# A trunk step with gathered experts: dots spread over the latent mixing, sums laid later, modulation in four column groups

## The chip, the cores and the metric

One core of one Trainium2 chip runs the whole program. The metric is device time of one execution in microseconds (us). The kernel before takes 3267.99 us, the median of 3 runs (3265.26 to 3273.81).

## The reference, cut to what matters

Two trunk layers with shared shapes are applied to 128 context tokens and to 256 latent tokens, in float32, with a model width of 1024. In each layer the latent tokens also read 128 cached context tokens.

```python
def trunk_layer(x, cond, p, lambda_init, cache):
    sh1, sc1, g1, sh2, sc2, g2 = jnp.split(jax.nn.silu(cond) @ p['w_mod'] + p['b_mod'], 6, axis=-1)
    mix, ctx_tensors = token_mixing(modulate(x, sh1, sc1), p, lambda_init, cache)
    x = layer_norm_affine(DEEPNORM_ALPHA * x + g1[:, None] * mix, p['ln1_g'], p['ln1_b'])
    ffn = peer_ffn(modulate(x, sh2, sc2), p['peer_w_q'], p['peer_subkeys'], p['peer_u'], p['peer_v'])
    x = layer_norm_affine(DEEPNORM_ALPHA * x + g2[:, None] * ffn, p['ln2_g'], p['ln2_b'])

def peer_ffn(h, w_q, subkeys, u_tab, v_tab):
    ...
    half_s, half_i = lax.top_k(s, PEER_TOPK)
    ...
    experts = (i1 * PEER_N_KEYS + i2)            # 8 heads x 16 = 128 experts a token
    gates = jax.nn.softmax(best_s, axis=-1)
    ...
        act = jax.nn.gelu(jnp.einsum('td,tkd->tk', xt, jnp.take(u_tab, e, axis=0)), approximate=False) * g
        return jnp.einsum('tk,tkd->td', act, jnp.take(v_tab, e, axis=0))
```

`token_mixing` is one wide projection, four mixers (a spatial gating unit, a latent attention B, a neighbourhood attention C and a differential attention D), sigmoid gates of four branches and an output projection. `peer_ffn` is the costly part in bytes: each of the 128 tokens of a tile chooses 128 of 16384 experts, and the rows of both tables that it chose are read, 1024 float32 each. Six tiles (three in each layer) times 256 rows for each of 128 tokens are 805 MB.

## The kernel before, in words

**Stages and tiles.** `STAGES` has four stages: context of layer 0 (m = 0, one tile of 128 tokens), latents of layer 0 (m = 1, two tiles), context of layer 1 (m = 2), latents of layer 1 (m = 3). The six expert tiles are numbered in that order: 0, then 1 and 2, then 3, then 4 and 5. `stage_items` writes a stage as a list of small items, and `work()` joins the four lists into `WORK`. Kinds that matter here: `mod` (one of the 12 products of 512 columns of the modulation for a layer, L821), `modt` (its turn into columns), `macc` (a product's half by VectorE), `hT` (transposed modulated rows), `proj` (a projection piece, L859), `gate` (L870), `norms` (the norms of the projected pieces, on VectorE and ScalarE), `s` and `pt` and `o` and `ot` (scores, turned probabilities, outputs and turned outputs of an attention head), `br` (branches, L895), `mix` (the output projection, L1011), `ln1`, `h2T` and `h2`, `pq` (the queries of the expert choice, L1029), `ps` (their scores against the keys), `topk` (pieces of the choice, on VectorE, in groups of heads, eight groups a tile).

**Orders.** Every engine walks the same list `PROGRAM` (L391) and does its own part of each item; between engines there are semaphores. `schedule()` (L328) inserts the experts' items into `WORK`. `cost()` (L254) gives each work item a weight, `part()` (L318) finds the place at which a share of a stretch's weight is reached, and `deal()` (L262) spreads a list of items evenly by weight over a stretch. `beside()` puts sum steps of one tile between dots of another.

**An expert tile.** `u` is a dot: GpSimd asks for 128 rows of the first table, one for each token, by an indirect DMA (L1750, 0.524 MB), and VectorE multiplies them with the tokens' rows and sums (L1298). `gm`, `xw` and `zf` make the gated weights and turn them into diagonal stationary blocks `z`. `v` is a sum step: four asks of rows of the second table, then eight matmuls with 32 stationary columns each, in four column groups, that add four rows' shares in PSUM (L780); a tile has 32 steps (in `V_STEPS`). `fg`, `fin` and `fl` finish a tile. `ASKS` (L394) is the order in which GpSimd asks: the order of `u` and `v` in `PROGRAM`. Rows land in 21 cells (`row_cells`, L402): 11 in a buffer of its own (`ring`), and 10 in room that the mixing needs at other times (in `work`); all asks of tiles 0 and 3 (`TIGHT`), which run beside the mixing of the latents, use 11. An ask waits until its cell's last user is done. `experts` holds the chosen numbers of every tile.

**What stands where before.** The dots of a context tile (0 or 3) are dealt over the first half, by cost, of the latents' mixing, its 32 sum steps and its finish over the second half and the first two of the eight groups of the next choice; the dots of the next tile (1 or 4) start with the second group of its choice and go to the end of the stretch; its sums stand beside the dots of the tile after (2 or 5).

**Modulation.** In `mod` the 1024-long condition vectors (two of them, `silu` as 128 x 8 x 2) are stationary: eight matmuls with two stationary columns each, all into the same two rows of PSUM; then `modt` transposes. For layer 0 and j = 4 to 9 `mod_by_vector` is true: VectorE multiplies and adds the weight slots instead (`mod_products`, L1376 to 1389, 16 passes a product), and `modt` sums over partitions with a column of ones. These products lie between the projection pieces of the context.

**Evacuations.** Items that write PSUM take one of six banks in turn; `evacuator()` (L433) says whether ScalarE ("a") or VectorE ("v") copies the bank out: `o` and half of `pq` and `h2` are VectorE's. The weights of the mixing come in slots of 512 KB that SP asks for, six slots deep (17 at the head).

Of the kernel before, what the change touches and what calls it, by code (L numbers as in the profile page):

```python
# [8 lines left out]
I32 = mybir.dt.int32  # L9
# [36 lines left out]
K_ID, K_MA, K_IO, K_C16, K_S16, K_C32, K_S32, K_EPS, K_ON, K_W = 0, 128, 384, 400, 432, 464, 528, 592, 593, 594  # L46
# [121 lines left out]
def mod_by_vector(l, j):  # L168
    return l == 0 and 4 <= j < 10


def mod_items(l, parts):

    out, parts = [], list(parts)
    for n, j in enumerate(parts):
        if mod_by_vector(l, j):
            out += [("macc", mod_stage(l), j, k, l) for k in range(2)] + [modt(l, j)]
        else:
            out += [("mod", mod_stage(l), j, l)] + ([modt(l, parts[n - 1])] if n else [])
    return out if mod_by_vector(l, parts[-1]) else out + [modt(l, parts[-1])]  # L180


def stage_items(m):
# [8 lines left out]
    for j in range(7):  # L192
        out += [("proj", m, j, i) for i in range(T)]
        if m in CONTEXT:

            out += ([modt(l, 3 + j)] if j else [])
            if j < 6:
                out += [("macc", m, 4 + j, k, l) for k in range(2)] if mod_by_vector(l, 4 + j) else [("mod", m, 4 + j, l)]
# [129 lines left out]
def schedule():  # L328
# [11 lines left out]
    for m in CONTEXT:  # L340
# [3 lines left out]
        half = part(first, chosen, 0.5)  # L344
        dots = dots_of(n)
        if m:
            set_(finish_items(n - 1), PLACE[("begin", 3)])
        lay(dots[8 * (m > 0):], first, half)
        set_(turn(n), half + 2)
        last = PLACE[("topk", m + 1, 0, 2, 0)]  # L350
        lay(sums_list(n, True), half + 3, last)
        if m == 0:
            one, two = dots_of(1), dots_of(2)
            lay(one, PLACE[("topk", 1, 0, 1, 2)], PLACE[("begin", 2)])
# [3 lines left out]
            lay(two[:6] + turn(1) + beside(two[6:], sums_of(1), 6) + finish_items(1), b, middle)  # L358
# [11 lines left out]
def sums_list(n, finish):  # L370
    return flat(sums_of(n)) + (finish_items(n) if finish else [])
# [46 lines left out]
for _x in WORK:  # L418
# [4 lines left out]
    elif _x[0] == "ln1":  # L423
# [5 lines left out]
FIXED_BY = {"proj": "a", "gate": "a", "sgu": "v", "mq": "v", "kv": "a", "mqt": "v", "mkt": "a", "pt": "a", "ot": "a",  # L429
            "gb": "a", "o": "v", "br": "v", "mix": "v", "fg": "a", "fl": "v", "xi": "v", "xw": "a"}  # L430


def evacuator(x):  # L433
    kind = x[0]
    if kind in ("hT", "h2T", "h2", "ps"):
        return "av"[x[3] % 2]
    if kind == "pq":
        return "av"[x[2] % 2]
    if kind in ("mod", "modt"):
# [9 lines left out]
NO_PSUM = ("begin", "macc", "norms", "outs", "ln1_rows", "ln1", "topk", "u", "gm", "zf", "v", "fin")  # L449
# [13 lines left out]
D_HEADS = [x for x in ROWS if heads_of(x[0])[x[1]][1] == "D" and x[2] == 0]  # L463
C_HEADS = [x for x in ROWS if heads_of(x[0])[x[1]][1] == "C" and x[0] in LATENT]
# [3 lines left out]
for _x in WORK:  # L468
# [3 lines left out]
    elif _x[0] == "macc":  # L472
        SLOTS += [("mod", _m, _x[4], _x[2], 2 * _x[3] + q) for q in range(2)]
# [1377 lines left out]
```

## Time and profile before

| what | value |
| --- | --- |
| median of 3 runs | 3267.99 us |
| the profiled execution | 3269.04 us |
| its span | 3267.2 us |
| TensorE busy | 1955.7 us, 60% |
| VectorE busy | 1771.5 us, 54% |
| ScalarE busy | 375.9 us, 12% |
| GpSimd busy | 1694.6 us, 52% |
| DMA | 1070.98 MB, 328 GB/s over the span, 805.40 MB of them asked by GpSimd |
| chain that ended last | TensorE 38%, VectorE 23%, GpSimd 14%, DMA 13%, issue 12% |

The mean granted clock of TensorE is 0.781 of full speed. No engine is busy for most of the span, so the span has to be cut in stretches. Those used below, in us from its start:

- **A**, 0 to 147: modulation and context projections of layer 0
- **B**, 147 to 352: context mixing to the query scores
- **C**, 352 to 571: choice for tile 0, the rest of the latents' projections, their norms
- **D**, 571 to 948: latent mixing, first scores to the query scores
- **E**, 948 to 1240: choice for tiles 1 and 2, with the dots of tile 1
- **F**, 1240 to 1890: context stage of layer 1 beside sums of tile 1, dots and sums of tile 2
- **G**, 1890 to 1950: a short stretch with the first dots of tile 3
- **H**, 1950 to 2097: projections and norms of the latents in layer 1
- **I**, 2097 to 2484: latent mixing in layer 1
- **J**, 2484 to 2780: choice for tiles 4 and 5, with the dots of tile 4
- **K**, 2780 to the end: sums of tile 4, dots and sums of tile 5, finish

### The profile page before, as it was taken

The page shows a single profiled execution, that of the slowest core. Times are in us where ns is not written, and L with a number is a line of the kernel's source. Part 1 is how long each engine was busy: PE and PEld are TensorE (multiplying, and loading weights), DVE is VectorE, ACT ScalarE, POOL GpSimd, SP SyncE. Part 2 cuts the span into 40 slices and gives each one's busy share as a digit, 9 for nine tenths or more (in the row PEclk, how much of TensorE's full clock was granted, in tenths as well). Part 3 has the DMA queues.
Part 4 walks back from the last instruction along what each step waited for, and adds up shares of the span by engine and source line. Part 5 has one row for each costly group of instructions (what it writes and reads, how often), then busy time and mean ns, then how long its engine had stood idle before and what let it go on. Part 6 is the DMA issues. An engine that isn't in the chain of part 4 may idle for free.

```text
span 3267.2 us, 29211 instructions
## 1 busy us (share of the span) xinstructions
PE 1955.7 (60%) x9808; PEld 1122.2 (34%) x9808; DVE 1771.5 (54%) x4513; ACT 375.9 (12%) x914; POOL 1694.6 (52%) x1540
## 2 busy tenths in 40 slices
PE   7899732989870007656679539698986000233465
PEld 3586511757450002214455114565654000000111
DVE  4532599732339995344531475973125999544400
ACT  1121001221010001011111001232101000000000
POOL 0000376533338666556645627663335766777775
PEclk9889965899995558877889869888998555566677
DMA  8756697878779779999999949896888877999998
GB/s 325 295 182 223 234 377 264 319 264 316 278 259 339 266 262 381 420 418 419 419 419 419 419 178 405 328 362 243 318 292 290 294 260 261 349 420 419 417 419 340
DMA packets 296212, 1070.98 MB, mean 328 GB/s; under 512 B 33537, under 2 KB 36353, under 8 KB 295297
## 3 DMA queue, kind: packets, MB, share of 16 engines
q0 software_dynamic: 221184, 805.40, 65.3%
q1 hardware_dynamic: 71712, 253.16, 20.3%
q10 hardware_dynamic: 3168, 10.55, 0.8%
q8 instruction: 81, 1.33, 0.2%
q14 instruction: 67, 0.54, 0.0%
HBM read 1065.67 MB, written 3.31 MB: 327 GB/s over the span
## 4 chain that ended last, share of the span: by engine, by line
PE 38%; DVE 23%; POOL 14%; DMA 13%; issue 12%; ACT 1%; SPq 0%; DVEq 0%; ACTq 0%; POOLq 0%
PE psum L870 8%; POOL ring L1750 8%; DMA ring<-in_peer_v,v_experts 7%; POOL work L1750 6%; PE psum L780 6%; PE psum L859 5%; DVE ring L1298 5%; PE psum L1029 5%; DMA work<-in_peer_v,v_experts 4%; PE psum L895 3%; PE psum L1011 3%; DVE work L1298 2%; PE psum L821 2%; PE psum L972 1%; DVE work L1477 1%
## 5 line engine op out<-in xcount | busy, mean ns | idle before, releaser
L1750 POOL DMA_INDIRECT ring<-in_peer_u,experts x520 | 640.9, 1233 | 731.9 <-DVE experts L1529 374.1
L1750 POOL DMA_INDIRECT ring<-in_peer_v,v_experts x520 | 512.6, 986 | 542.4 <-PE psum L780 393.9
L780 PE MATMUL psum<-ring,z 128*32 128x512 f32 x2080 | 377.5, 762 | 228.6 <-DMA ring<-in_peer_v,v_experts 175.8
L1298 DVE CUSTOM_DVE_ANT_0 ring<-ring,work 128x1024 f32<-128x1024 f32 x264 | 320.1, 1226 | 143.7 <-DMA ring<-in_peer_u,experts 138.9
L1298 DVE CUSTOM_DVE_ANT_0 work<-work 128x1024 f32<-128x1024 f32 x248 | 299.9, 1225 | 153.2 <-DMA work<-in_peer_u,experts 149.7
L1750 POOL DMA_INDIRECT work<-in_peer_u,experts x248 | 291.3, 1174 | 168.1 <-issue 61.7
L1044 PE MATMUL psum<-consts,work 128*128 128x128 f32 x6 | 2.7, 447 | 626.7 <-DVE experts L1529 626.7
L780 PE MATMUL psum<-work,z 128*32 128x512 f32 x992 | 234.4, 872 | 207.7 <-DMA work<-in_peer_v,v_experts 133.6
L1298 DVE CUSTOM_DVE_ANT_0 ring<-ring,h2a 128x1024 f32<-128x1024 f32 x256 | 305.0, 1223 | 63.3 <-DMA ring<-in_peer_u,experts 61.2
L870 PE MATMUL psum<-work,wring 128*128 128x256 f32 (+1 forms) x1760 | 328.1, 346 | 0.0
L870 PEld LDWEIGHTS psum<-work,wring 128*128 128x128 f32 x1760 | 287.5, 199 | 50.9 <-issue 22.7
L1750 POOL DMA_INDIRECT work<-in_peer_v,v_experts x248 | 249.6, 1006 | 106.9 <-issue 70.2
L780 PEld LDWEIGHTS psum<-ring,z 128*32 128x32 f32 x2080 | 75.8, 127 | 430.7 <-issue 428.7
L1044 PEld LDWEIGHTS psum<-consts,work 128*128 128x128 f32 x6 | 1.1, 182 | 629.6 <-issue 629.6
L859 PE MATMUL psum<-wring,work 128*128 128x512 f32 (+1 forms) x504 | 195.3, 548 | 4.5 <-DVE work L1365 4.0
L1692 DVE SCALAR_TENSOR_TENSOR work<-work,psum 128x256 f32<-128x256 f32 (+1 forms) x128 | 44.6, 352 | 244.1 <-PE psum L895 232.0
L780 PEld LDWEIGHTS psum<-work,z 128*32 128x32 f32 x992 | 44.9, 137 | 335.4 <-issue 334.9
L1029 PE MATMUL psum<-work,wring 128*128 128x256 f32 (+1 forms) x864 | 154.7, 339 | 0.0
L1029 PEld LDWEIGHTS psum<-work,wring 128*128 128x128 f32 x864 | 136.0, 191 | 25.9 <-issue 13.4
L859 PEld LDWEIGHTS psum<-wring,work 128*128 128x128 f32 x504 | 92.8, 196 | 107.1 <-issue 101.7
L821 PE MATMUL psum<-wring,silu 128*2 128x512 f32 x248 | 118.0, 625 | 18.0 <-DMA wring<-in_wpack 17.5
L1715 DVE COPY work<-psum 128x128 f32<-128x128 f32 (+1 forms) x32 | 11.5, 358 | 207.5 <-PE psum L1029 207.5
(202 smaller groups left out, 2553.6 us busy)
## 6 DMA issues: line engine op xcount, KB each, us to landing
wring<-in_wpack SPq DMA_DIRECT2D x370, 512.0 KB, 7.1
ring<-in_wpack SPq DMA_DIRECT2D x98, 512.0 KB, 5.9
ring<-in_peer_u,experts POOLq DMA_INDIRECT x520, 6.4
ring<-in_peer_v,v_experts POOLq DMA_INDIRECT x520, 8.0
work<-in_rows ACTq DMA_DIRECT2D x4, 1024.0 KB, 8.0
work<-in_peer_u,experts POOLq DMA_INDIRECT x248, 6.2
work<-in_peer_v,v_experts POOLq DMA_INDIRECT x248, 9.0
wring<-in_wpack SPq DMA_DIRECT2D x16, 160.0 KB, 5.7
```

The lines of the kernel that those rows point to most:

```text
L780: last = nc.tensor.matmul(psum[QUARTER * c:QUARTER * (c + 1), 6 + q, :], z[:, at:at + QUARTER], row(("v", n, o))[:, 512 * q:512 * (q + 1)] ...
L821: last = nc.tensor.matmul(out[0:2, :], silu[:, kk, :], w[:, k, :], start=(kk == 0), stop=(kk == KD - 1))
L859: last = nc.tensor.matmul(outb[i][:, 0:width], v.hT[:, kk, i * P:(i + 1) * P], w[:, k, 0:width], start=(kk == 0), stop=(kk == KD - 1))
L870: last = nc.tensor.matmul(out[:, 0:N], w[:, k, :], v.hT[:, k, :], start=(k == 0), stop=(k == KD - 1))
L895: last = nc.tensor.matmul(out[:, 0:N], w[:, k, c:c + P], v.outT[b][:, k, :], start=(k == 0), stop=(k == BRANCH_K[b] - 1))
L972: nc.tensor.matmul(out[:, 0:nk], q, k, start=True, stop=True).then_inc(psum_full, 1)
L1011: last = nc.tensor.matmul(outb[i], v.merged[:, kk, i * P:(i + 1) * P], w[:, k, :], start=(kk == 0), stop=(kk == KD - 1))
L1029: last = nc.tensor.matmul(out[:, 0:N], w[:, k, :], v.hT[:, k, :], start=(k == 0), stop=(k == KD - 1))
L1298: nc.vector.tensor_tensor_reduce(row(key), row(key), h2_of(t), 1.0, 0.0, ALU.mult, ALU.add, dots[:, k:k + 1]).then_inc(dots_ready, 1)
L1477: step(nc.vector.match_replace(src(c), vals(c)[:, 0:8], src(c), LOWEST))
L1692: ins = nc.vector.scalar_tensor_tensor(out=dst, in0=v.sg[:, n % 4, :], scalar=1.0, in1=bank(it)[:, 0:N], op0=ALU.add, op1=ALU.mult)
L1750: pool.indirect_dma_start(row(key), None, a["peer_" + what], bass.IndirectOffsetOnAxis(ap=index, axis=0)).then_inc(got[ROW_CELL[key]], 16)
```

## The change

1. **Modulation.** `silu` is padded from 2 to `QUARTER` = 32 columns (the other 30 are zero), and the eight matmuls of a product go to four column groups of 32 (`c = QUARTER * (kk % 4)`), two in each. ScalarE copies all 128 rows, and `modt` is a matmul with two columns `sum_up` that add the groups. All products go this way; `mod_by_vector`, `macc` and `mod_products` are gone, and with them the VectorE copies of `mod`.
2. **Schedule.** The dots of a context tile are dealt up to 0.88 of the stretch (0.5 before). Ten of its 32 sum steps follow before the choice, ten lie under the first two groups of the choice, and the last twelve are put beside the dots of the next tile, with the finish. The dots of tiles 1 and 4 start with them, after the second group. In the stretch behind, only names change and what follows from the new costs.
3. **Costs.** `mod` 5 instead of 7, `topk` 1 a piece instead of 12 / `HEAD_GROUPS`; `deal` and `part` use them.
4. **Cells.** The number of cells changes at a tile's first dot and not by the ask's own tile, so that the late sums of tiles 0 and 3 that lie beside dots of tiles 1 and 4 use 21 cells.
5. **`experts`** holds two tiles (even and odd) instead of all.
6. **Evacuations.** All of `o`, `pq` and `h2` are ScalarE's. `o` of the heads that are not D multiplies with the reciprocal sum in the copy, so it waits for `sums_turned`, a new semaphore that VectorE's reciprocal raises.

```diff
@@ cost
-    return {"mod": 7, "modt": 1, "macc": 6, "hT": 1, "proj": 7, "norms": 12 * T, "gate": 1.8 * T, "sgu": 1, "tt": 1,
+    return {"mod": 5, "modt": 1, "hT": 1, "proj": 7, "norms": 12 * T, "gate": 1.8 * T, "sgu": 1, "tt": 1,
...
-            "mix": 7, "ln1": 9, "h2T": 2, "h2": 1, "pq": 1.8 * T, "ps": 1, "topk": 12 / HEAD_GROUPS}.get(x[0], 0)
+            "mix": 7, "ln1": 9, "h2T": 2, "h2": 1, "pq": 1.8 * T, "ps": 1, "topk": 1}.get(x[0], 0)
@@ schedule
         chosen = PLACE[("topk", m + 1, 0, 0, 0)]
-        half = part(first, chosen, 0.5)
-        dots = dots_of(n)
+        late = part(first, chosen, 0.88)
+        dots, sums, next_dots = dots_of(n), sums_of(n), dots_of(n + 1)
         if m:
             set_(finish_items(n - 1), PLACE[("begin", 3)])
-        lay(dots[8 * (m > 0):], first, half)
-        set_(turn(n), half + 2)
-        last = PLACE[("topk", m + 1, 0, 2, 0)]
-        lay(sums_list(n, True), half + 3, last)
+        lay(dots[8 * (m > 0):], first, late)
+        set_(turn(n), late + 2)
+        lay(flat(sums[:10]), late + 3, chosen)
+        two = PLACE[("topk", m + 1, 0, 2, 0)]
+        lay(flat(sums[10:20]), chosen, two)
+        lay(beside(next_dots, sums[20:], 6) + finish_items(n), two, PLACE[("begin", 2)] if m == 0 else end)
         if m == 0:
-            one, two = dots_of(1), dots_of(2)
-            lay(one, PLACE[("topk", 1, 0, 1, 2)], PLACE[("begin", 2)])
+            dots = dots_of(2)
...
-            lay(two[:6] + turn(1) + beside(two[6:], sums_of(1), 6) + finish_items(1), b, middle)
+            lay(dots[:6] + turn(1) + beside(dots[6:], sums_of(1), 6) + finish_items(1), b, middle)
...
         else:
-            lay(dots_of(4), PLACE[("topk", 3, 0, 1, 2)], end)
-            five = dots_of(5)
-            set_(five[:6] + turn(4) + beside(five[6:], sums_of(4), 6) + finish_items(4), end)
+            dots = dots_of(5)
+            set_(dots[:6] + turn(4) + beside(dots[6:], sums_of(4), 6) + finish_items(4), end)
@@ row_cells
+    room = RINGS
     for at, key in enumerate(ASKS):
-        c = min(range(RINGS if key[1] in TIGHT else CELLS), key=lambda i: when[i])
+        if key[0] == "u":
+            room = RINGS if key[1] in TIGHT else CELLS
+        c = min(range(room), key=lambda i: when[i])
@@ FIXED_BY and evacuator
-            "gb": "a", "o": "v", "br": "v", "mix": "v", "fg": "a", "fl": "v", "xi": "v", "xw": "a"}
+            "gb": "a", "o": "a", "pq": "a", "h2": "a", "br": "v", "mix": "v", "fg": "a", "fl": "v", "xi": "v", "xw": "a"}
@@ TensorE: mod and modt
-                                last = nc.tensor.matmul(out[0:2, :], silu[:, kk, :], w[:, k, :], start=(kk == 0), stop=(kk == KD - 1))
+                                c = QUARTER * (kk % 4)
+                                last = nc.tensor.matmul(out[c:c + QUARTER, :], silu[:, kk, :], w[:, k, :], start=(kk < 4), stop=(kk >= 4))
...
+                            last = nc.tensor.matmul(out[:, 2 * n:2 * n + 2], v.modacc[:, j % 2, n * P:(n + 1) * P], sum_up, start=True, stop=True)
@@ ScalarE
-                        taken(nc.scalar.copy(v.modacc[0:2, it[2] % 2, :], bank(it)[0:2, :]))
+                        taken(nc.scalar.copy(v.modacc[:, it[2] % 2, :], bank(it)))
...
+                    elif kind == "o":
...
+                            act.wait_ge(sums_turned, SOFT_NO[(m, w)])
+                            taken(nc.scalar.activation(v.proj[:, i, c:c + 64], bank(it)[:, 0:64], ACT.Copy, scale=stat[:, 112 + r:113 + r]))
...
+                    elif kind == "pq":
@@ VectorE
-                def mod_products(m, j, half, l):
...
+                        if what != "D":
+                            nc.vector.reciprocal(rr, rr).then_inc(sums_turned, 1)
+                            continue
```

## Rows read from the trace of the kernel before

**Rows 1.** Busy us (x instructions) of TensorE, its loads, VectorE, ScalarE, GpSimd; clock, DMA, GB/s

```profile
0.00:147.00 147.00, 119.70 (x344) 57.52 (x344) 77.34 (x145) 18.10 (x30) 0.20 (x4) 0.88 0.77 301
147.00:352.00 205.00, 193.65 (x1238) 157.70 (x1239) 54.41 (x201) 41.85 (x124) 0.00 (x0) 0.95 0.57 198
352.00:571.00 219.00, 85.76 (x289) 48.84 (x287) 201.03 (x549) 25.17 (x52) 138.52 (x106) 0.69 0.86 320
571.00:948.00 377.00, 350.75 (x1805) 243.44 (x1805) 137.21 (x353) 70.06 (x173) 148.89 (x146) 0.95 0.82 293
948.00:1240.00 292.00, 17.03 (x106) 7.96 (x103) 279.35 (x782) 16.12 (x25) 192.72 (x153) 0.53 0.81 280
1240.00:1890.00 650.00, 468.05 (x2566) 222.72 (x2568) 250.74 (x618) 77.58 (x227) 388.48 (x376) 0.85 1.03 418
...
2097.00:2484.00 387.00, 355.07 (x1782) 244.40 (x1785) 157.57 (x384) 71.25 (x174) 170.15 (x161) 0.93 0.82 302
2484.00:2780.00 296.00, 19.59 (x126) 8.80 (x118) 281.27 (x789) 15.98 (x25) 197.09 (x158) 0.54 0.83 282
2780.00:3267.00 487.00, 212.67 (x1122) 52.30 (x1122) 169.26 (x285) 8.96 (x29) 353.23 (x364) 0.68 0.98 395
```

**Rows 2.** Timeline of A, TensorE and VectorE: start us, us, operation (x matmuls)

```profile
34.08 7.03 PE L821 MATMUL psum<-ring,silu 128*2 128x512 f32 x16
...
44.84 1.98 PE L859 MATMUL psum<-ring,work 128*128 128x512 f32 x4 [1.46 <-DVE work L1365]
...
51.81 7.03 PE L859 MATMUL psum<-ring,work 128*128 128x512 f32 x16
...
134.21 9.36 DVE L1384 SCALAR_TENSOR_TENSOR work<-ring,silu,work 128x512 f32<-128x512 f32 x14
```

**Rows 3.** Timeline of TensorE in D: one sum step (16 records)

```profile
710.99 1.92 PE L780 MATMUL psum<-ring,z 128*32 128x512 f32 x16
```

**Rows 4.** Windows of the dots' line L1298: VectorE busy (x records), clock, DMA, GB/s

```profile
352.00:517.70 165.70, 90.53 (x150) 0.71 0.92 342
536.00:571.30 35.30, 24.76 (x42) 0.69 0.80 283
```

**Rows 5.** Timeline of VectorE: two dots back to back

```profile
537.20 1.22 DVE L1298 CUSTOM_DVE_ANT_0 ring<-ring,h2a 128x1024 f32<-128x1024 f32 x1
...
538.34 1.22 DVE L1298 CUSTOM_DVE_ANT_0 ring<-ring,h2a 128x1024 f32<-128x1024 f32 x1
```

**Rows 6.** Windows of the sum steps' line L780: TensorE, loads, clock, DMA, GB/s

```profile
571.00:813.00 242.00, 32.27 (x256) 6.86 (x256) 0.94 0.84 302
2097.00:2346.00 249.00, 32.51 (x240) 6.72 (x240) 0.92 0.86 321
```

**Rows 7.** Timeline of TensorE: last sum steps after mix, first queries

```profile
842.73 3.64 PE L780 MATMUL psum<-ring,z 128*32 128x512 f32 x32
...
868.45 3.62 PE L1029 MATMUL psum<-work,wring 128*128 128x256 f32 x16
```

**Rows 8.** Window of the densest part of D, columns as in rows 1

```profile
571.00:630.00 59.00, 55.70 (x247) 43.29 (x247) 50.54 (x117) 17.28 (x46) 40.41 (x32) 0.85 0.93 345
```

**Rows 9.** Windows of the asks' line L1750: GpSimd busy (x asks), clock, DMA, GB/s

```profile
970.50:1200.70 230.20, 162.09 (x128) 0.51 0.84 290
1200.70:1871.50 670.80, 404.12 (x384) 0.83 1.01 408
2739.60:3267.00 527.40, 379.95 (x384) 0.66 0.96 385
```

**Rows 10.** Single asks on GpSimd's timeline, then groups of asks in 978:1200 and 2800:3090

```profile
2487.83 0.93 POOL L1750 DMA_INDIRECT ring<-in_peer_v,v_experts  x1 [0.30 <-issue]
...
2788.81 1.99 POOL L1750 DMA_INDIRECT work<-in_peer_u,experts  x1 [0.30 <-issue]
...
L1750 POOL DMA_INDIRECT ring<-in_peer_u,experts x66 | 85.0, 1288 | 33.6 <-DVE dots L1298 18.7 <-issue 14.9
...
L1750 POOL DMA_INDIRECT ring<-in_peer_u,experts x59 | 55.3, 937 | 18.0 <-issue 18.0
```

More of the change, by code:

```diff
@@ L175, in mod_items @@
     for n, j in enumerate(parts):
[L176 to L180, printed above, removed]
+        out += [("mod", mod_stage(l), j, l)] + ([modt(l, parts[n - 1])] if n else [])
+    return out + [modt(l, parts[-1])]
 def stage_items(m):
@@ L197, in stage_items @@
             if j < 6:
-                out += [("macc", m, 4 + j, k, l) for k in range(2)] if mod_by_vector(l, 4 + j) else [("mod", m, 4 + j, l)]
+                out += [("mod", m, 4 + j, l)]
     out += [("norms", m)] + gates_first(m)
@@ L505 @@
 for _s in SLOTS:
-    if _s[0] in ("in", "out") or _s[0] == "mod" and not mod_by_vector(_s[2], _s[3]):
+    if _s[0] in ("in", "out", "mod"):
         if _s[-1] < 3:
@@ L666, in build @@
         ident = consts[:, K_ID:K_ID + P]
-        ones = consts[:, K_ON:K_ON + 1]
+        sum_up = consts[:, K_SU:K_SU + 2]
         VIEW = [Views(work, M_WORDS, len(tiles), 0 if m else HEAD_BASE) for m, (_, tiles) in enumerate(STAGES)]
@@ L738, in _ @@
                             sp.wait_ge(part_used, PART_NO[before])
-                        elif before[0] == "mod" and mod_by_vector(before[2], before[3]):
-                            sp.wait_ge(macc_ready, before[3] - 3)
                         else:
@@ L825, in _ @@
                         out = room(it)
-                        by_vector_ = mod_by_vector(it[3], j)
-                        if not by_vector_:
-                            evacuated(pe, ("mod", m, j, it[3]))
-                        else:
-                            pe.wait_ge(macc_ready, j - 3)
-                        for n in range(4):
-                            if not by_vector_:
-                                last = nc.tensor.transpose(out[:, 2 * n:2 * n + 2], v.modacc[0:2, j % 2, n * P:(n + 1) * P], ident[0:2, 0:2])
-                            else:
-                                for c in range(2):
-                                    last = nc.tensor.matmul(out[:, 2 * n + c:2 * n + c + 1], v.modacc[:, c, n * P:(n + 1) * P],
-                                                            ones, start=True, stop=True)
+                        evacuated(pe, ("mod", m, j, it[3]))
+                        for n in range(4):
+                            last = nc.tensor.matmul(out[:, 2 * n:2 * n + 2], v.modacc[:, j % 2, n * P:(n + 1) * P], sum_up, start=True, stop=True)
                         last.then_inc(psum_full, 1)
@@ L1231, in _ @@
                         square_roots(1, 1.0)
-                    elif kind == "h2" and it[3] == 0:
+                    elif kind == "h2":
+                        q = it[3]
                         full(act, it)
-                        taken(nc.scalar.copy(h2_of(tiles[it[2]])[:, 0:512], bank(it)))
-                    elif kind == "pq" and it[2] % 2 == 0:
+                        taken(nc.scalar.copy(h2_of(tiles[it[2]])[:, 512 * q:512 * (q + 1)], bank(it)))
+                    elif kind == "o":
+                        w = it[2]
+                        i, what, h = heads_of(m)[w]
+                        r = LOCAL[(m, w, 0)]
+                        full(act, it)
+                        if w == 0 and m not in LATENT:
+                            act.wait_ge(stored, 16 * 6 * (l + 1))
+                        if what == "D":
+                            taken(nc.scalar.copy(v.proj[:, i, OUT_D + P * h:OUT_D + P * (h + 1)], bank(it)[:, 0:P]))
+                        else:
+                            c = (OUT_B if what == "B" else OUT_C) + 64 * h
+                            act.wait_ge(sums_turned, SOFT_NO[(m, w)])
+                            taken(nc.scalar.activation(v.proj[:, i, c:c + 64], bank(it)[:, 0:64], ACT.Copy, scale=stat[:, 112 + r:113 + r]))
+                    elif kind == "pq":
                         full(act, it)
```

102 lines of the change are left out of this document (25 added, 77 removed).

## The prediction

> **What bounds the kernel now.** I read the stages first [rows 1]: one execution is a string of stages with different limits. Read the busy columns, the clock and the GB/s of each row together. A is not full on any engine. B, D and I are TensorE's (92 to 94% busy, clock 0.93 to 0.95). C, E and J are VectorE's (92 to 96% busy, while TensorE has 39%, 6% and 7% and its clock falls to 0.69 to 0.54). F and K are the gathers': 418 and 395 GB/s, TensorE 72% and 44% busy. H begins as TensorE's and ends as VectorE's. So work that leaves D or I saves TensorE time, dots that leave C save VectorE time, gathers put into E or J are free only as far as GpSimd can issue them there, and nothing that only trims TensorE or ScalarE in F or K counts.
>
> **Part 1, modulation in column groups (A).** Now a product j is eight 128x512 matmuls on two columns, 7.03 us, and for j = 4 to 9 it is 16 VectorE passes (the 14 accumulating ones 9.36 us) with TensorE waiting between its projection pieces of 7.03 us each [rows 2]. The new product has the shape of an expert-sum step, 32 stationary columns in four column groups, eight matmuls: 1.92 us [rows 3]. The four first products ended at 41.1 (34.08 + 7.03). They now end when their 16 weight slots are there: from about 10 us (41.1 less four times 7.7, with the turns) at 1.25 us a slot (0.524 MB at F's 418 GB/s), near 30, so the projections start at 34.5 in place of 44.8 (the L859 pieces follow the last product by 3.7 now). From there TensorE has eight pieces of 7.0 (six of the context, two of the latents), a narrow one of some 4, transposes 3, six products 11.5, six turned sums about 7: 82, and the gates start near 118 instead of 147: **-27**. Bounds: -43 if only the slots pace it (60 of 1.25 from 30), -19 if pieces run at A's mean clock of 0.88. ScalarE's copies of 128x512 take the place of VectorE's and stay beside the next piece. The products of layer 1 lie in F and give nothing.
>
> **Part 2, fewer dots in C and H.** The planner deals 132 items (128 dots, 4 products of gates) over a cost. Before: 0.5 x 606.2 / 132 = 2.30 an item; norms of the latents stand at cost 177.4, their first scores at 226.4: 78 and 99 items before them. After (a choice piece costs 1 instead of 3, a modulation 5): 0.88 x 518.2 / 132 = 3.45; the places stand at 89.4 and 138.4: 26 and 40. The trace agrees with the first count: 75 dots ahead of the norms, 21 behind them (two records a dot) [rows 4]. Back to back a dot holds VectorE 1.15 us [rows 5]. Before the norms 50 dots go: -57, and with a third as many gathers wanted at once about 8 us of the waits at the first dots; behind them 7 dots: -8. **C: -73** (bounds -50, if TensorE's mods and gates of C, waiting on ScalarE's in-order queue, end last, to -80). In H the same sum for layer 1 (124 items) moves 75 to 42 before the scores, but the 20 ahead of the norms lie beside TensorE's projections and are free; 13 behind them count: **-15** (0 to -17).
>
> **Part 3, D and I.** In D 16 sum steps take 32.3 us of the stretch where TensorE has no gap, in I 15 take 32.5 [rows 6]; one more stands between the two halves of mix. The new list keeps ten steps, all at the end, a step or two more than stand there now. TensorE: -31 and -29. Five steps that go were free: between mix and the queries, TensorE waits for VectorE's norms, 842.7 to 868.5 [rows 7]. Into just that stretch about nine of the late dots fall (items 121 to 130): +10 each. The other 50 meet a VectorE 36% busy in D [rows 1]; in the densest part of D now (571 to 630) it is 86% busy and TensorE still 94% [rows 8], so I charge 5 us for the D heads, whose weights VectorE makes. The evacuations of o, pq and h2 go to ScalarE, 19% busy in D: nothing, their cover is the next matmul; without it each would add its copy of about 0.4 us. **D -16, I -14** (bounds: -31 with the dots hidden; all 59 moved dots exposed, below).
>
> **Part 4, the price: E with F, J with K.** The asks (one indirect gather of 128 rows, 0.524 MB) go out in list order, so counts of L1750 tell tiles: tile 1's dots are asked from 970.5 to 1200.7, then comes F's list; tile 5's begins at 2739.6 [rows 9]. An undisturbed ask takes 0.94 and 0.30 between: 1.24 us. Beside dots in E they take 1.28 (with the gap 1.58), back to back with dots 1.99 (2.29) [rows 10]. Now E has 128 asks. After it has 33 more first (steps 10 to 19, less what 11 cells hold ahead): 41 to 52 us, so the dots, which VectorE reaches after two groups of choice (8 groups and 128 dots make 292: 30 us), wait some 18 us; then 128 + 48 asks behind them. I take 1.41 an ask, the middle between 1.24 and 1.58, since a starved VectorE disturbs less. F's list then starts 46 + 176 x 1.41 = 294 us after E's start, now 1200.7 - 948 = 253: +41. Ends: 11 (1.24) and 71 (1.58). Part comes back: F's 384 asks now run at 408 GB/s, the first ones slow beside dots; I give back 12 of the 18 us that 418 would. **E and F +29**. J and K likewise: 2739.6 - 2484 = 256, +38; K's 384 asks take 527 us to the end, some 24 of it the last landing and the finish; 384 x 1.24 is 476, and I give back 18 of the 27: **+20**. VectorE, with about 250 us left for those dots, no longer bounds E by itself. In F the sums of tile 2 move ahead of the choice; F is bound by bytes, and VectorE now waits for tile 3's rows there anyway: 0. K's list is unchanged. B: 0, or 5 either way.
>
> **Sum.** -27 - 73 - 16 + 29 - 15 - 14 + 20 = -96. The profiled execution took 3269.0 (span 3267.2 and 1.8 around it), 1 us over the median of 3268.0: 3269 - 96 = 3173, and 7 for turns that I cannot see (the sums' finish now stands at the end of E and J): **3180 us**.
>
> **Rivals.** (a) *Asks are not slowed.* If dots spread among gathers leave asks at 1.24, F's list starts 11 us late, paid back in F; part 4 is nothing: 3130. For it: in K, with as many dots per us, asks are near 0.94 all along [rows 10]. Against: in E VectorE runs choice pieces between dots, at no fixed phase. The Trainium skill (SBUF — State Buffer, Who interferes with whom) points this way: an instruction with two SBUF inputs meets only GpSimd's reads, and descriptor making is thought to need the write side; the trace's 1.28 and 1.99 speak against it here. Chance 0.24. (b) *GpSimd becomes the bound of E and J*, and the kernel is slower: if rows come late in bunches, VectorE runs back-to-back dots and holds asks at more than 1.58. The savings elsewhere are 145; the list starts cost 2 x (46 + 176c - 254) - 30, which eats them at c = 1.68. At c = 1.8: 188, so 3312. For it: 1.58 is already near; against: 2.29 stands only where no choice piece lies between. Chance 0.16. (c) *D and I become VectorE's.* Every moved dot delays TensorE by 1.15: 59 in D, 49 in I, 124 for the 30 that I charge: 3180 + 94 = 3274, no change. Against: the densest part of D. Chance 0.08. (d) *Column groups do not run side by side* for the modulation: ten products at 7.03 take back some 35: 3215. Against: rows 3 have the same shape. Chance 0.04. The forecast itself has 0.48.
>
> **Numbers.** Faster: the forecast, (a) and (d), 0.76; same (within 0.3%, about what a measurement of this kernel can tell from no change): (c), 0.08; slower: (b), 0.16. The range goes from 3115, (a) with the better bound of A, to 3285, the forecast with 1.58 an ask (3240), (c) and a little; it leaves out most of (b).
>
> **What would show it.** In the changed profile: gates of the context near 118 with no VectorE multiplications ahead of them; the norms of the latents some 95 us earlier, the scores 100; D at some 360 us, with TensorE's waits on VectorE between mix and the queries grown by 10; E at 310 to 325 instead of 292, with VectorE waiting for rows near its third choice group and asks between 0.94 and 1.28 there; F and K as many us as now, less 10 to 20. It is wrong if the norms come less than 70 us early (ScalarE or TensorE then bounds C), if D does not shrink (c), if E stays at 292 (a), or if it passes 360 (b).

## The result and the profile after

The changed kernel takes 3245.32 us (median of 5 runs, 3239.39 to 3248.33) against 3269.11 us for the kernel before (5 runs): a ratio of 0.9922, 95% interval 0.9905 to 0.9938. It is faster by 24 us, where 89 were forecast; 3245 lies inside the range, but the gain is about a quarter of the forecast one. The profiled execution has a span of 3243.5 us, against 3267.2.

These are the windows of the changed kernel at its own stage borders; columns as in [rows 1]. In order they are A, B, C, D, then E up to the first ask for tile 2, the list of tile 2 (F), I, J up to the first ask for tile 5, and K.

```profile
0.00:120.00 120.00, 102.01 (x407) 45.88 (x407) 14.29 (x45) 23.02 (x40) 0.20 (x4) 0.96 0.94 367
120.00:323.00 203.00, 191.27 (x1237) 155.47 (x1237) 47.99 (x180) 48.37 (x146) 0.00 (x0) 0.96 0.58 202
323.00:464.00 141.00, 84.28 (x299) 51.21 (x297) 132.98 (x431) 21.21 (x48) 58.38 (x49) 0.72 0.77 287
464.00:829.00 365.00, 316.70 (x1489) 240.71 (x1493) 190.91 (x431) 80.81 (x204) 137.50 (x125) 0.90 0.77 273
829.00:1155.00 326.00, 69.08 (x361) 14.45 (x365) 262.15 (x748) 13.33 (x22) 256.70 (x211) 0.60 0.93 340
1155.00:1828.00 673.00, 433.88 (x2618) 231.16 (x2610) 252.63 (x602) 86.03 (x252) 394.60 (x384) 0.80 1.02 407
...
2042.00:2405.00 363.00, 313.18 (x1489) 237.90 (x1493) 179.25 (x411) 80.97 (x204) 123.37 (x115) 0.91 0.73 256
...
2405.00:2721.00 316.00, 71.62 (x361) 14.51 (x357) 261.83 (x748) 13.33 (x22) 250.24 (x210) 0.59 0.95 348
2721.00:3243.00 522.00, 218.96 (x1187) 58.07 (x1178) 190.09 (x326) 14.62 (x37) 378.40 (x384) 0.68 0.99 392
```

Set beside [rows 1] and [rows 9], with the prediction's terms (us). E runs here from the query scores to the first ask of F's list, 948 to 1200.7 before; J likewise, 2484 to 2739.6.

| stage | before | after | measured | forecast |
| --- | --- | --- | --- | --- |
| A | 147 | 120 | -27 | -27 |
| B | 205 | 203 | -2 | 0 |
| C | 219 | 141 | -78 | -73 |
| D | 377 | 365 | -12 | -16 |
| E | 253 | 326 | +73 | +41 |
| F | 671 | 673 | +3 | -12 |
| G and H | 225 | 214 | -11 | -15 |
| I | 387 | 363 | -24 | -14 |
| J | 256 | 316 | +60 | +38 |
| K | 527 | 522 | -5 | -18 |
| sum | | | -23 | -96 |

All that the change was to win is there, and a little more: A, C, D, H and I give 152 us where 145 were forecast. The price is 133 us in E and J, where 79 were forecast, and F and K, from which 30 were to come back, gave 2. Those are the two things to settle.

For E, these are GpSimd's groups in the changed kernel, 876.4 to 1153.8, which is the list of tile 1 (128 asks for dots and 48 for sums):

```profile
L1698 POOL DMA_INDIRECT ring<-in_peer_u,experts x68 | 86.8, 1276 | 20.7 <-issue 20.1 <-PE psum L766 0.6
L1698 POOL DMA_INDIRECT work<-in_peer_u,experts x60 | 73.3, 1222 | 18.3 <-issue 18.0 <-PE psum L766 0.3
L1698 POOL DMA_INDIRECT work<-in_peer_v,v_experts x28 | 38.5, 1376 | 8.5 <-issue 8.5
L1698 POOL DMA_INDIRECT ring<-in_peer_v,v_experts x20 | 26.2, 1309 | 6.1 <-issue 6.1
```

Before, asks of this line waited here for dots and for the choice, as the second group of the kernel before, 970.5 to 1200, shows beside the first in [rows 10]:

```profile
L1750 POOL DMA_INDIRECT work<-in_peer_u,experts x62 | 77.1, 1244 | 49.1 <-DVE dots L1298 17.8 <-DVE experts L1529 16.2 <-issue 15.1
```

Now nearly every gap is "issue", 0.3 us an ask, and the engine goes from one ask to the next. E belongs to GpSimd. The asks for sums, 0.94 us undisturbed, take 1.31 to 1.38 here. GpSimd's timeline shows the same on single asks, and behind them stand the dots that VectorE ran at that time:

```profile
882.70 0.93 POOL L1698 DMA_INDIRECT work<-in_peer_u,experts  x1 [0.30 <-issue]
883.93 1.27 POOL L1698 DMA_INDIRECT work<-in_peer_v,v_experts  x1 [0.30 <-issue]
885.51 0.94 POOL L1698 DMA_INDIRECT work<-in_peer_v,v_experts  x1 [0.30 <-issue]
886.76 1.97 POOL L1698 DMA_INDIRECT work<-in_peer_v,v_experts  x1 [0.30 <-issue]
...
883.17 1.23 DVE L1291 CUSTOM_DVE_ANT_0 work<-work 128x1024 f32<-128x1024 f32 x1 [16.63 <-DMA work<-in_peer_u,experts]
...
885.50 1.27 DVE L1291 CUSTOM_DVE_ANT_0 work<-work 128x1024 f32<-128x1024 f32 x1
...
886.70 1.21 DVE L1291 CUSTOM_DVE_ANT_0 work<-work 128x1024 f32<-128x1024 f32 x1
```

The times say more than the mean. The ask of 886.76 starts 0.06 us after a dot that ends at 887.91, and ends at 888.73, 0.82 behind that dot; the ask of 883.93 likewise ends 0.80 behind its dot. Of the 176 asks of this list, 72 start while a dot has between 0.44 and 1.17 us to go. Every one of them ends 0.81 us (0.80 to 0.82) after that dot and takes 1.72 us on the mean. The 52 that start while no dot runs take 0.94. Of the 45 that start in the last 0.2 us of a dot, 40 take under 1.0, and the 7 that start within 0.03 us of a dot's start (as at 885.51) take 0.94. So what an ask costs here depends on where in a dot it starts.

For F and K, the DMA line of the two pages tells what the table can't. The line of before, and then that of after:

```profile
GB/s 325 295 182 223 234 377 264 319 264 316 278 259 339 266 262 381 420 418 419 419 419 419 419 178 405 328 362 243 318 292 290 294 260 261 349 420 419 417 419 340
```

```profile
GB/s 394 293 194 167 351 221 283 218 280 293 389 320 334 328 377 409 409 410 409 409 406 409 405 172 253 272 223 272 203 362 367 332 336 355 388 409 410 409 409 331
```

Where bytes bind (slices 17 to 23 and 36 to 39) the ceiling is 409 now and was 419, for the same transfers.

### The profile page after: what moved, and what is told of

Same layout as the page of the kernel before. It is cut to its first block, busy times and chain, and to the rows that moved or that the text cites. A ratio compares the mean times of both kernels' runs of the same rounds, so it can differ in the third digit from the quotient of the medians.

```text
span 3243.5 us, 29284 instructions
## 1 busy us (share of the span) xinstructions
PE 1944.1 (60%) x9928; PEld 1130.3 (35%) x9928; DVE 1671.4 (52%) x4303; ACT 410.1 (13%) x1029; POOL 1675.7 (52%) x1540
## 4 chain that ended last, share of the span: by engine, by line
PE 35%; POOL 26%; DMA 19%; DVE 11%; issue 9%; ACT 1%; SPq 0%; POOLq 0%; DVEq 0%; ACTq 0%
POOL ring L1698 13%; POOL work L1698 13%; DMA ring<-in_peer_v,v_experts 10%; PE psum L848 9%; PE psum L837 6%; DMA work<-in_peer_v,v_experts 5%; PE psum L766 5%; PE psum L1007 4%; PE psum L873 3%; DVE ring L1291 3%; PE psum L989 2%; PE psum L950 1%; DMA work<-in_peer_u,experts 1%; PE psum L974 1%; DMA wring<-in_wpack 1%
## 5 line engine op out<-in xcount | busy, mean ns | idle before, releaser
L1698 POOL DMA_INDIRECT ring<-in_peer_u,experts x528 | 616.7, 1168 | 1017.5 <-DVE dots L1291 475.0
L766 PE MATMUL psum<-ring,z 128*32 128x512 f32 x1872 | 404.1, 827 | 509.2 <-DMA ring<-in_peer_v,v_experts 377.8
L1698 POOL DMA_INDIRECT ring<-in_peer_v,v_experts x468 | 472.5, 1010 | 296.2 <-PE psum L766 136.1
L766 PE MATMUL psum<-work,z 128*32 128x512 f32 x1200 | 290.3, 889 | 464.7 <-DMA work<-in_peer_v,v_experts 355.3
L1291 DVE CUSTOM_DVE_ANT_0 work<-work 128x1024 f32<-128x1024 f32 x240 | 290.5, 1225 | 253.7 <-DMA work<-in_peer_u,experts 249.7
L1698 POOL DMA_INDIRECT work<-in_peer_v,v_experts x300 | 315.1, 1050 | 122.8 <-issue 88.1
L848 PE MATMUL psum<-work,wring 128*128 128x256 f32 (+1 forms) x1760 | 324.9, 345 | 0.0
L1698 POOL DMA_INDIRECT work<-in_peer_u,experts x240 | 271.1, 1130 | 103.9 <-issue 70.7
L848 PEld LDWEIGHTS psum<-work,wring 128*128 128x128 f32 x1760 | 287.6, 198 | 40.6 <-issue 8.2
L766 PEld LDWEIGHTS psum<-work,z 128*32 128x32 f32 x1200 | 55.9, 141 | 608.4 <-issue 607.7
L1007 PE MATMUL psum<-work,wring 128*128 128x256 f32 (+1 forms) x864 | 157.2, 341 | 0.0
L1007 PEld LDWEIGHTS psum<-work,wring 128*128 128x128 f32 x864 | 136.3, 192 | 30.8 <-issue 18.4
L873 PE MATMUL psum<-work,wring 128*128 128x256 f32 (+1 forms) x560 | 119.1, 365 | 2.3 <-ACT work L1197 2.2
L873 PEld LDWEIGHTS psum<-work,wring 128*128 128x128 f32 x560 | 97.0, 210 | 28.4 <-issue 10.0
```

The lines of the kernel that those rows point to most:

```text
L766: last = nc.tensor.matmul(psum[QUARTER * c:QUARTER * (c + 1), 6 + q, :], z[:, at:at + QUARTER], row(("v", n, o))[:, 512 * q:512 * (q + 1)] ...
L848: last = nc.tensor.matmul(out[:, 0:N], w[:, k, :], v.hT[:, k, :], start=(k == 0), stop=(k == KD - 1))
L873: last = nc.tensor.matmul(out[:, 0:N], w[:, k, c:c + P], v.outT[b][:, k, :], start=(k == 0), stop=(k == BRANCH_K[b] - 1))
L1007: last = nc.tensor.matmul(out[:, 0:N], w[:, k, :], v.hT[:, k, :], start=(k == 0), stop=(k == KD - 1))
L1291: nc.vector.tensor_tensor_reduce(row(key), row(key), h2_of(t), 1.0, 0.0, ALU.mult, ALU.add, dots[:, k:k + 1]).then_inc(dots_ready, 1)
L1698: pool.indirect_dma_start(row(key), None, a["peer_" + what], bass.IndirectOffsetOnAxis(ap=index, axis=0)).then_inc(got[ROW_CELL[key]], 16)
```

## The experiments

**The kernel before once more**, unchanged, to see whether 419 belongs to the kernel.

> The kernel before once more, for a profile taken beside those of the next three kernels. Theory: in the changed kernel the two stretches that are bound by gathered bytes moved 409 GB/s where the kernel before moved 418 to 419, and this belongs to the change; then this run shows 418 to 419 again, and its 384 asks of the first such stretch take 669 us. Rival: the rate varies from run to run whatever the kernel; then it may show 409 here, and the same 384 asks take some 680 us or more.

It took 3272.25 us and moved 419 again, in a window of its tile 2 sums (columns as in [rows 1]); from its first ask for tile 2 to its first for tile 3, 1200.0 to 1870.2, it took 670 us, where it was 671 by the same measure. The ceiling belongs to the kernel.

```profile
1642.50:1869.00 226.50, 172.40 (x1177) 95.22 (x1175) 69.29 (x225) 26.02 (x66) 123.85 (x128) 0.89 1.03 419
```

**The old schedule in the changed kernel.**

```diff
-            ... "topk": 1}.get(x[0], 0)
+            ... "topk": 12 / HEAD_GROUPS}.get(x[0], 0)
...
-        late = part(first, chosen, 0.88)
+        half = part(first, chosen, 0.5)
... (the rest of schedule() as before)
```

> The changed kernel with the schedule and the choice's cost of before (modulation in column groups and the moved evacuations stay). Theory (what the new schedule wins in the choice and mixing stretches, about 78 + 11 and 11 + 24 us, it gives back under the choice of the next tiles, +73 and +60, because GpSimd asks there at 1.58 us apiece): the gates start near 120, the first part of the latents' stage takes 219 us as before, the tile 1 stretch is back at 253 us from the query scores to the next list, and the total is 3240, within 10 of the changed kernel. Rival (the schedule is worth its 70 to 100 us and another part of the change costs them): 3310 or more.

3273.64 us, ratio 1.0011 (0.9999 to 1.0022). The stages came out as expected: gates at 118, C 216, and E, the third row below, 255. But the total is not 3240: without the schedule the rest of the change is worth nothing. The 29 us of A (147 to 118) are spent again in F and K, the rows of 688 and 540 us (671 and 527 before).

```profile
0.00:118.00 118.00, 101.18 (x405) 45.09 (x405) 14.29 (x45) 22.76 (x39) 0.20 (x4) 0.97 0.95 372
322.00:538.00 216.00, 81.20 (x297) 51.19 (x296) 197.99 (x544) 25.12 (x51) 132.07 (x104) 0.68 0.86 320
919.00:1174.00 255.00, 15.52 (x119) 8.12 (x117) 242.02 (x685) 15.60 (x23) 168.21 (x135) 0.54 0.83 283
1174.00:1862.00 688.00, 432.67 (x2558) 224.26 (x2558) 282.57 (x699) 86.02 (x251) 403.48 (x384) 0.80 1.01 397
...
2727.00:3267.00 540.00, 210.54 (x1123) 52.85 (x1123) 209.42 (x388) 10.70 (x32) 386.86 (x384) 0.65 0.97 376
```

So the lower ceiling comes with some part other than the schedule. Modulation and evacuations do nothing in K. What the next runs test is where things lie: `silu` grew from 64 to 1024 bytes a partition, `experts` shrank from 1536 to 1024, and the buffers allocated behind them moved. Within 256 bytes it is `silu` alone that moves them, since the 512 bytes of `experts` are two times 256. The program's addresses show it: before, `work` and `ring`, into which rows are gathered, start at a multiple of 256 bytes and the weight ring at 128 beyond one; in the changed kernel all of them start 64 bytes off a multiple of 128 (192 and 64 within 256).

**Sixteen unused words ahead of the weight ring**, which bring the three buffers of the changed kernel back to the old places within 256 bytes; and the same 16 words in the kernel before, which put its buffers 64 bytes off.

```diff
+        sb("pad", 16)
         wring = sb("wring", W_RING * W_SLOT)
```

> The changed kernel with 16 unused words (64 bytes a partition) set ahead of the weight ring, so that the rows' and slots' buffers start at the same place within 256 bytes as in the kernel before (work and ring at 0, weight ring at 128; in the changed kernel 192 and 64). Theory (a 4096-byte packet that lands 64 bytes off takes 162 to 163 ns in place of 159, which costs the byte-bound stretches 17 and 13 us): packets at 159, 418 to 419 GB/s in those stretches, 25 to 40 us less than the changed kernel, 3205 to 3220. Rival (the lower rate comes from other parts of the change, such as ScalarE's evacuations or the wider condition tile): 409 GB/s stays and the time is 3240 to 3250.

> The kernel before with the same 16 words, which puts its buffers 64 bytes off (work and ring at 64, weight ring at 192 within 256 bytes). Theory: 409 GB/s and packets at 162 to 163 ns, 25 to 40 us slower than before, 3295 to 3310. Rival: 419 GB/s and 3270.

With them the changed kernel takes 3221.95 us, ratio 0.9848 (0.9826 to 0.9869), 23 us less than without; the kernel before takes 3297.07, ratio 1.0083 (1.0067 to 1.0098), 26 us more. The second came as expected; of the first, 25 to 40 us and 3205 to 3220 were expected, so it fell just short. Both ways the ceiling follows the place. First the changed kernel with the words, the list of tile 2 and a stretch of tile 5's sums; then the kernel before with them, the same two stretches.

```profile
1150.00:1808.00 658.00, 435.69 (x2618) 232.43 (x2610) 251.93 (x599) 85.93 (x252) 397.46 (x386) 0.81 1.02 417
...
3040.00:3190.00 150.00, 86.52 (x533) 23.31 (x529) 7.57 (x14) 4.66 (x13) 113.13 (x122) 0.78 1.03 419
```

```profile
1201.00:1886.00 685.00, 468.11 (x2510) 221.47 (x2510) 289.49 (x721) 79.66 (x230) 412.15 (x384) 0.81 1.01 399
...
3112.00:3262.00 150.00, 83.33 (x521) 22.73 (x513) 7.50 (x14) 4.66 (x13) 113.27 (x121) 0.81 1.03 409
```

F is 658 us with the words, 673 without. K hardly moved, 522 to 521, though its ceiling rose as well; the row of K with the words is

```profile
2699.00:3220.00 521.00, 221.31 (x1187) 58.42 (x1179) 189.76 (x326) 14.64 (x37) 379.71 (x385) 0.66 0.98 393
```

Its 384 asks go out back to back, the gaps nearly all "issue", 0.3 us: 380 us of asks and 117 of gaps, 497 us of the 521, or 1.29 an ask. In K it is GpSimd that leaves little for the ceiling to give back. The kernel before, whose asks in K also wait 12 us for dots, lost 14 us in F and 11 in K by the words.

The packet records of the trace give the size of it: the time of a 4096-byte packet on GpSimd's queue while tile 2's sums run, and the start of `ring` within 256 bytes.

```
kernel              ring at   mean ns   median ns   GB/s
before                    0     159.3         159    419
changed                 192     163.4         161    408
changed, 16 words         0     160.0         159    416
changed, 8 words        224     163.2         162    409
before, 16 words         64     163.4         162    409
```

In tile 5's sums, where next to no weights are moved, the gathers' packets alone show it: 159.2 ns before and 163.1 in the changed kernel. Over a whole run the median packet of this queue takes 159 ns in each of the five, so the place costs time only where bytes bind.

**Eight words instead of sixteen**, which put the buffers 32 bytes off a multiple of 128.

> The changed kernel with 8 unused words (32 bytes) instead of 16, which puts the rows' buffers 32 bytes short of a multiple of 128 bytes (224 within 256), the weight ring at 96. It asks which places are dear. If only multiples of 128 bytes are cheap: 409 GB/s or less in the byte-bound stretches, 3240 to 3260. If the place 64 is the dear one alone: 419 GB/s and 3215 to 3225.

3251.32 us in a single execution and 409 GB/s: the dear place is not 64 alone, 32 off is as dear. The weights of the kernel before land 128 beyond a multiple of 256, and their packets in the same stretch take 159.4 ns as well (163.5 at 64 in the changed kernel), which speaks for 128 being enough; no run put the gathered rows there. Other offsets were not tried.

**Dots up to 0.75 of the stretch, 20 sum steps before the choice, 6 under its first two groups, 6 beside the next dots**; and a step further, 0.65 with 26, 4 and 2. Neither has the 16 words.

```diff
-        late = part(first, chosen, 0.88)
+        late = part(first, chosen, 0.75)
-        lay(flat(sums[:10]), late + 3, chosen)
+        lay(flat(sums[:20]), late + 3, chosen)
-        lay(flat(sums[10:20]), chosen, two)
+        lay(flat(sums[20:26]), chosen, two)
... (and sums[26:] in place of sums[20:] beside the next dots)
```

> The changed kernel with the dots dealt up to 0.75 of the stretch, 20 sum steps laid before the choice, 6 under its first two groups and 6 beside the next dots. Theory (a sum step costs 4 x 1.58 = 6.3 us of GpSimd beside dots and 1.92 us or nothing of TensorE in the mixing): the scores come 6 us later, the mixing takes 8 to 15 us longer, and the stretch from the query scores to the next list falls from 326 and 316 to between 260 and 290; in total 50 to 90 us less than the changed kernel, 3160 to 3195. Rival (that stretch is as long because rows or cells come late, wherever the sums lie): it stays above 310 and the total is 3240 to 3270.

> The same with the dots dealt up to 0.65, 26 sum steps before the choice, 4 under its first two groups and 2 beside the next dots. Theory: the scores come 14 us later than in the changed kernel, the mixing takes 20 to 25 us longer, the stretch under the choice falls to 255 to 280, where VectorE binds it; total 3160 to 3200, within 20 of the kernel with 0.75. Rival: 3250 or more.

With 0.75: 3178.22 us, ratio 0.9709 (0.9684 to 0.9733), 67 us less than the changed kernel. With 0.65: 3201.05, ratio 0.9785 (0.9761 to 0.9809). First the kernel with 0.75, then that with 0.65: C, D, E, F, and J of each.

```profile
325.00:474.00 149.00, 81.25 (x300) 47.76 (x298) 139.76 (x444) 21.46 (x48) 68.02 (x55) 0.73 0.79 287
474.00:844.00 370.00, 333.15 (x1649) 239.51 (x1653) 183.34 (x419) 82.29 (x207) 169.99 (x160) 0.94 0.87 319
844.00:1113.00 269.00, 46.33 (x257) 14.52 (x256) 258.39 (x739) 12.99 (x20) 213.15 (x170) 0.57 0.94 337
1113.00:1791.00 678.00, 429.00 (x2558) 226.95 (x2558) 255.75 (x610) 86.03 (x252) 398.09 (x385) 0.80 1.02 404
...
2381.00:2652.00 271.00, 47.11 (x263) 14.11 (x261) 258.67 (x739) 13.35 (x21) 215.14 (x171) 0.56 0.93 332
```

```profile
325.00:486.00 161.00, 83.85 (x303) 52.19 (x301) 148.32 (x458) 21.70 (x48) 76.67 (x62) 0.72 0.79 291
486.00:870.00 384.00, 345.48 (x1740) 241.30 (x1741) 174.95 (x404) 82.55 (x209) 189.71 (x178) 0.93 0.90 331
870.00:1109.00 239.00, 27.26 (x165) 10.85 (x163) 233.90 (x665) 12.63 (x19) 190.02 (x146) 0.55 0.92 324
1109.00:1802.00 693.00, 421.85 (x2558) 223.61 (x2558) 281.31 (x690) 86.17 (x252) 402.60 (x384) 0.79 1.00 395
...
2411.00:2650.00 239.00, 27.38 (x167) 10.26 (x165) 233.68 (x665) 12.85 (x19) 189.87 (x146) 0.55 0.91 319
```

Ten sum steps more in D cost it 5 us at 0.75 (365 to 370), and C 8; E falls by 57 and J by 45, as expected. At 0.65 VectorE has 98% of E (233.9 of 239) and of J, so it binds there, as expected, but at 239 us and not at 255 to 280. The 30 us that E wins over 0.75 are paid with 12 in C, 14 in D and 15 in F, and the kernel is 23 us behind that with 0.75, where 20 at most were expected.

**Thin dots for tiles 1 and 4**, to price the ask itself.

```diff
+                    some = 64 if n in (1, 4) else D
-                    nc.vector.tensor_tensor_reduce(row(key), row(key), h2_of(t), ...
+                    nc.vector.tensor_tensor_reduce(row(key)[:, 0:some], row(key)[:, 0:some], h2_of(t)[:, 0:some], ...
```

> The changed kernel with the dots of tiles 1 and 4 over the first 64 of 1024 elements only (the rest of these products is left out), everything else in place, the asks and their order too. Theory (a running dot lengthens the ask beside it, 0.94 to about 1.27 on the mean): the asks of tile 1's list take 0.94 to 1.0 each, so the list of 176 takes about 220 us in place of 279, or what VectorE's choice leaves of it, and likewise for tile 4; total 3110 to 3150. Rival (asks are long because many gathers are in flight, or because of their cells): they stay at 1.2 or more, and the list at 260 or more.

3148.33 us in a single execution; its result leaves most of those products out, so it is a price and not a kernel. GpSimd's groups, 870.6 to 1093.4, the same list as above:

```profile
L1699 POOL DMA_INDIRECT ring<-in_peer_u,experts x68 | 65.5, 964 | 20.7 <-issue 18.6 <-DVE dots L1292 1.8 <-PE psum L766 0.3
L1699 POOL DMA_INDIRECT work<-in_peer_u,experts x60 | 57.1, 952 | 18.3 <-issue 17.7 <-DVE dots L1292 0.6
L1699 POOL DMA_INDIRECT work<-in_peer_v,v_experts x28 | 26.8, 958 | 8.5 <-issue 8.5
L1699 POOL DMA_INDIRECT ring<-in_peer_v,v_experts x20 | 19.6, 982 | 6.1 <-issue 4.6 <-DVE dots L1292 1.5
```

The same asks into the same cells take 0.95 to 0.98 us, and the list 223 us in place of 279, at a higher rate of bytes (409 GB/s, against 331). So it is the dots running beside them that lengthen the asks, not the gathers in flight nor the cells.

**Both gains together**, and two variations of the kernel with 0.75 and the 16 words: 24, 4 and 4 sum steps; and all twelve late steps under the first two groups.

> Both together: dots up to 0.75, 20 and 6 and 6 sum steps, and the 16 words. Theory: the two gains add, 3178 less 25 to 40: 3138 to 3153. Rival: the pad changes nothing here, 3175 to 3180.

> Dots up to 0.75 with the 16 words, 24 sum steps before the choice, 4 under its first two groups, 4 beside the next dots (20, 6 and 6 gave 3151.5). Theory: 16 asks fewer at 1.58 in each stretch under the choice, 25 us less there down to VectorE's 253 or so, against 4 steps more in the mixing, at 2 us to 5 us each: 3130 to 3155. If the steps in the mixing are paced by rows (more than 6 us a step) it is no faster, 3155 to 3170.

> Dots up to 0.75 with the 16 words, 20 sum steps before the choice and all other 12 under its first two groups, none beside the next dots. Theory (an ask costs 1.24 where VectorE runs choice pieces alone and 1.58 beside dots): 24 asks in each layer become 0.34 us cheaper, 8 us a layer, so long as VectorE, whose dots start later, does not become the bound: 3135 to 3150. Rival (VectorE waits for its first rows and ends the stretch later by what they come late, some 30 us): 3160 to 3200.

Together: 3151.51 us, ratio 0.9635 (0.9621 to 0.9649), 94 us less than the changed kernel. With 24, 4 and 4: 3151.24, ratio 0.9644 (0.9622 to 0.9666), no different: the lists of tiles 1 and 4 are each 10 us shorter (232 for 243), and F and K 11 and 12 us longer (673 for 662, 531 for 519). With none beside the dots: 3187.07, ratio 0.9748 (0.9735 to 0.9761), 36 us worse; the theory of that run failed. There the dots' rows are first asked at 897 where it was 866; the list of tile 2 starts at the same time (1107 and 1109), but VectorE is behind. GpSimd's waits at the head of that list, 1106 to 1210:

```profile
POOL work L1699 <- DVE dots L1292: 20.7, 3, 18.1
```

F takes 680 us for it instead of 662, half of the 36: the rival of that run.

**The evacuations of o, pq and h2 back on VectorE**, with the 16 words.

```diff
-            ... "o": "a", "pq": "a", "h2": "a", ...
+            ... "o": "v", ...
...
+    if kind == "pq":
+        return "av"[x[2] % 2]
... (half of h2 likewise, and the copies themselves as before)
```

> The changed kernel with the 16 words, and with the evacuations of o and of half of pq and h2 back on VectorE as before. The prediction put this part at nothing, since their cover is the next matmul. If that holds: 3215 to 3230, as the changed kernel with the 16 words (3222). Rival (a copy on VectorE now queues behind a dot of 1.2 us, in a mixing that has 75 to 90 dots in each layer, and some 34 copies in each wait half a dot or more): the latent mixing takes 10 to 25 us longer in each layer, total 3240 to 3270.

3229.69 us, ratio 0.9868 (0.9851 to 0.9885). The interval overlaps that of 0.9848, so the run does not settle it; D and I are each 5 or 6 us longer in its windows (366 and 365, against 361 and 359), half the least that the rival asked for.

## Why the prediction was wrong, step by step

**Part 1 held.** Gates at 120 where 118 was forecast. (That both wins read 27 is chance: 147 less 118 is 29.) In the head the two matmuls of a slot take 1.05 us, and the slots, which come 1.28 us apart, pace them; later a whole product takes the 1.92 us of the forecast, as the timeline of TensorE shows:

```profile
18.02 1.05 PE L808 MATMUL psum<-wring,silu 128*32 128x512 f32 x4 [0.23 <-DMA wring<-in_wpack]
19.31 1.05 PE L808 MATMUL psum<-ring,silu 128*32 128x512 f32 x4 [0.24 <-DMA ring<-in_wpack]
...
82.06 1.92 PE L808 MATMUL psum<-ring,silu 128*32 128x512 f32 x16
```

Rival (d) is out.

**Part 2 held.** The scores come 107 us earlier (571 to 464), 100 forecast; counting items by cost was enough. G and H gave 11 of 15.

**Part 3 held for D (-12 for -16) and was short for I (-24 for -14).** Rival (c) is out: the stretch between mix and the queries grew in D from 26 to 34 us, 10 forecast, and TensorE's waits for the D heads from 10.6 to 15.3, 5 forecast. In I that stretch grew only from 29 to 32 us, so 7 of the 10 charged there were not needed. The moved evacuations may hold some 5 us a layer; that is not shown.

**Part 4 failed, in two terms.** The first is the step "I take 1.41 an ask, the middle between 1.24 and 1.58, since a starved VectorE disturbs less". The list took 278.5 us for 176 asks, 1.58 each, and in J 271.2, 1.54: the upper bound worked out from [rows 10]. That is 176 x 0.17 = 30 us in E and 23 in J. VectorE is starved (80% busy in E, 96% before), and yet the mean ask of the list is what it was: 1.28 us (224.8 / 176, from the four groups above) against 1.27 (162.09 / 128 in [rows 9]). The mean of before already was one over dots and choice pieces in turn, and nothing in the profile spoke for less. A VectorE that waits for rows still has a dot running at the start of 124 of the 176 asks, and it is there that an ask is held. GpSimd as the bound of E and J, which the sum of part 4 and rival (b) share, is what happened, at the upper end of part 4's range; asks above 1.58, which (b) wanted, did not come, and below its break-even of 1.68 the kernel is still faster. Rival (a), asks not slowed, is out by these means, and thin dots shows why. What spoke for (a), 0.94 in K [rows 10], is a matter of where asks start: in 2800 to 3090 of the kernel before, 101 of the 109 asks that start while a dot runs do so in its last 0.2 us, and take 0.95.

The Trainium skill (SBUF — State Buffer, Who interferes with whom) has a VectorE instruction with two SBUF inputs contend only with a GpSimd instruction that reads SBUF. An ask takes 1.22 to 1.38 us beside dots of 1024 elements and 0.95 to 0.98 beside dots of 64, so it does contend. The rows name `experts` and `v_experts`, which lie in SBUF, as inputs of the ask, so this does not speak against the Trainium skill, as it did in the prediction's reading; which access of the ask is held, no run shows.

The prediction itself put 1.58 an ask at 3240, close to the 3245 measured. That is luck in part: 28 of the 30 us that were to come back in F and K did not, and against them stand 7 us more of savings, 7 less in E and J (133 for 140) and 7 for turns that were not needed.

The second is "I give back 12 of the 18" in F, and 18 in K. F gave nothing, because the change lowered the ceiling of the bytes, which no term of the sum had. With the 16 words F takes 658 us, 13 less than before: the 12 were there. K takes 521 with them, and only 6 of its 18; there the words are not what was missing. The prediction wanted 18 of the 27 us between 503 and 384 x 1.24 = 476, and with the words the asks of K take 497, 1.29 each: 28 of them start inside a dot with more than 0.2 us to go and are held, 1.60 us on the mean, which is 18 us more than at 0.94. So K's term failed by the price of an ask as well. The prediction went through the change's operations and left out its allocations: the wider `silu` is part 1 of the change, and its 240 words shift the buffers behind it. The old schedule in the changed kernel shows the loss by itself: 29 us won in A, 30 lost in F and K (688 + 540, against 671 + 527), a total of +2.

The words and the list of sums together make up what was missing: 3151.5 is 28 us under the forecast of 3180.

## What to carry to other kernels

Cost a moved piece in the resource that binds where it lands. A sum step holds TensorE for 1.92 us in the mixing, and GpSimd for 4 x 1.58 = 6.3 us beside the dots; ten steps of each layer moved back, with dots up to 0.75, gave 67 us. When two engines disturb each other, look at the starts and ends of single instructions before taking a mean to another stretch. And look at the addresses of transfer targets after any change of an allocation: 16 unused words were worth 23 us here.

## What the runs showed of the hardware

Where bytes bind, a gathered 4096-byte packet takes 159 to 160 ns on the mean when its target in SBUF starts at a multiple of 256 bytes, and 163 when it starts 32 or 64 bytes off a multiple of 128; that is 416 to 419 against 408 to 409 GB/s. The Trainium skill (DMA: Bandwidth & Descriptors, How a descriptor splits into AXI transactions) has a transaction that reads start at a multiple of 256 bytes, and the first one of a descriptor that starts elsewhere at the boundary below. Here it is the start on the side that is written that matters: 64 off costs 2 to 3%, while packets of weights 128 off a multiple of 256 took 159.4. Why was not settled.

An indirect ask on GpSimd takes 0.94 us alone and up to 1.99 beside a running dot [rows 10]: one that starts inside a dot ends 0.81 us after the dot does. The same number of dots, cut to 64 of 1024 elements, leaves the mean ask at 0.95 to 0.98.
